# Keys and values summed in SBUF over eight rounds of two contraction tiles, in a diffusion block on eight cores

### What does this kernel compute?

```python
h   = rmsnorm(x, norm_g) * (1 + scale) + shift        # shift, scale, gate = silu(c) @ w_ada + b_ada
h_c = rmsnorm(ctx, norm_g) * (1 + scale_c) + shift_c  # the same with c_ctx
z = h @ w_in + b_in          # c_q 512, c_kv 512, k_pe 64, gate_a 1024, q_s 1024, k_s 256, v_s 256,
                             # gate_b 1024, mg_a 2048, mg_b 2048; of h_c only the keys and values
q_mla = (rmsnorm(c_q) @ w_uq)            # 8 heads, 128 + 64 rotary
kv    = (rmsnorm(c_kv) @ w_ukv)          # 8 heads, 128 keys + 128 values; k_pe is shared, rotary
a = softmax(q_mla k_all / sqrt(192)) v_all                     # 512 latent + 256 context keys
b = softmax([window |i-j| <= 128, context, sink]) v            # 16 heads of 64, 4 kv heads
y_a = (a * silu(gate_a)) @ w_branch_a
y_b = (b * silu(gate_b)) @ w_branch_b
out = (sigmoid(mg_a) * y_a + sigmoid(mg_b) * y_b) @ w_out
return rmsnorm(x + gate * out, final_g)
```

### What was edited?

The stream is in eight rounds. Round m brings four shift units (256 features), one unit with the 256 window keys and 256 window values together (ksv), one ckv unit, four scale units and, from the second round on, four units of the gate chunk before. Two contraction tiles of h are made in a round. The keys and values of a round are eight jobs of TensorE: two for the window keys, two for the window values, one for kpe (its weights stand in SBUF of their own from the start) and three for ckv, each over both contraction tiles of the round, in one of three pairs of PSUM banks. VectorE adds each job's result to sums in SBUF, the first round with the bias. The jobs stand every second step from step 11, from the 49th on every third step. The high part of h is kept for three rounds only, the low part takes the place of x. The splits of weights have four buffers. x is loaded as a whole ahead of the stream, its squares are summed over tiles by TensorE with a matrix of ones, and scale and shift are applied by ScalarE. The small tables come in fewer loads, and biases have two slots. The stream has 302 units, gb and qs stand ahead of ga, and the eighth gate chunk stands behind mg. Attention and what follows is as before but for its steps, by a few.

```diff
+ROUNDS = KT // 2
 STREAM = []
-for _n in range(4):
-    if _n > 1:
-        STREAM += [("ckv", 0, 2 * _n - 3)]
-    STREAM += [("shift", _n, a) for a in range(8)]
-    if _n:
-        STREAM += [("ckv", 0, 2 * _n - 2)]
-    STREAM += [("scale", _n, a) for a in range(8)]
-for _n in range(3):
-    STREAM += [("ckv", 0, 5 + _n)] + [("gate", _n, a) for a in range(8) if _n < 2]
-STREAM += [("cq", 0, a) for a in range(2)] + [("kpe", 0, 0)] + [("cq", 0, a) for a in range(2, 8)]
-for _n in range(8):
-    STREAM += [("ks", 0, _n) if _n < 4 else ("vs", 0, _n - 4)]
-    STREAM += [(("gb", "ga")[_n // 4], _n // 2 % 2, 4 * (_n % 2) + a) for a in range(4)]
-    if 4 <= _n < 7:
-        STREAM += [("uq", _n - 4, a) for a in range(2)]
-for _kind, _chunks, _units in (("qs", range(2), 8), ("mg", range(8), 8), ("wb", range(4), 4), ("wa", range(4), 4),
-                               ("wo", range(4), 8)):
-    for c in _chunks:
-        STREAM += [(_kind, c, a) for a in range(_units)]
-        if _kind == "mg" and c in (3, 6):
-            STREAM += [("gate", 2 + (c > 3), a) for a in range(8)]
+for _m in range(ROUNDS):
+    STREAM += run_of("shift", _m, 4) + [("ksv", 0, _m), ("ckv", 0, _m)] + run_of("scale", _m, 4)
+    if _m:
+        STREAM += run_of("gate", _m - 1, 4)
+STREAM += run_of("cq", 0, 8) + run_of("gb", 0, 8) + run_of("gb", 1, 8) + run_of("qs", 0, 8) + run_of("qs", 1, 8)
+STREAM += run_of("uq", 0, 2) + run_of("ga", 0, 4) + run_of("uq", 1, 2) + run_of("ga", 0, 8, 4) + run_of("uq", 2, 2) + run_of("ga", 1, 8)
...
+JOBS = 8
+KPE_JOB, CKV_JOB = 4, 5
+N_JOBS = ROUNDS * JOBS
+JOB0 = 11
+def job_step(j):
+    lead = min(j, 48)
+    return JOB0 + 2 * lead + 3 * (j - lead)
...
+plan(1, "rstd")
+for _k in range(6):
+    plan(1, "xn", _k)
...
+for _m in range(ROUNDS):
+    for _k in (2 * _m, 2 * _m + 1):
+        _s = last_unit("scale", _m) + 4 + _m if _m else last_unit("scale", 0)
+        plan(_s, "h", _k)
+        plan(_s, "h_lo", _k, dve=_m > 0)
+        if _k + 6 < KT:
+            plan(_s + 2, "xn", _k + 6)
+    for _kind, _free in (("ksv", KPE_JOB - 1), ("ckv", JOBS - 1)):
+        _u = AT[_kind, 0, _m]
+        plan(_u + 1 if _m < 2 else max(_u - 2, job_step(JOBS * (_m - 2) + _free) + 2), "split", _u)
+plan(6, "kpe_w")
+plan(14, "consts")
+for _j in range(N_JOBS):
+    plan(job_step(_j), "job", _j, dve=1)
...
-RAWS, WS = 12, 2
+RAWS, WS, HS = 12, 4, 3
...
+        def job_banks(j):
+            return 2 * (j % 3)
+        def job_out(j):
+            m, i, b = j // JOBS, j % JOBS, job_banks(j)
+            if i < KPE_JOB:
+                dst = (k_raw, v_f)[i // 2][:, i % 2, :].rearrange("p (b n) -> p b n", n=HALF)
+                return dst, ps[:, b:b + 2, 0:HALF]
+            if i == KPE_JOB:
+                return kpe_acc[:, :], two_banks(b)[:, 0:TOK]
+            t = 2 * (i - CKV_JOB)
+            return ckv[:, t:t + 2, :], ps[:, b:b + 2, :]
...
+            sp.dma_start(tables_in, ins["tables"]).then_inc(small_in, 16)
             for g in range(4):
                 ks = slice(4 * g, 4 * g + 4)
-                sp.dma_start(x_main[:, ks, :], ins["x_main"][:, ks, :]).then_inc(x_in[g], 16)
-                sp.dma_start(x_rest[:, ks, :], ins["x_rest"][:, ks, :]).then_inc(x_in[g], 16)
-                load(1 + g)
-                for dst, name in consts[4 * g:4 * g + 4]:
-                    sp.dma_start(dst, ins[name]).then_inc(const_in, 16)
-            for g in range(5, (U_END + 1) // 2):
+                sp.dma_start(x[:, ks, :], ins["x"][:, ks, :]).then_inc(x_in[g], 16)
+            for g in range(2):
+                load(g)
+            sp.dma_start(kpe_raw[:, :, :], ins["w_kpe"]).then_inc(kpe_in, 16)
+            for g in range(2, 6):
+                load(g)
+            for dst, name in ((blob[:, :], "blob"), (mask_f[:, :], "mask"), (kv_rows[:, :, :], "kv_rows"),
+                              (rope_own_t[:, :], "rope_own"), (q_g[:, :], "q_g")):
+                sp.dma_start(dst, ins[name]).then_inc(const_in, 16)
+            for g in range(6, U_END // 2):
...
+                if kind in MOD_KINDS:
+                    if a == 0:
                         pe.wait_ge(silu_ready, 1)
+                    wait_raw(u)
+                    for k in range(4):
+                        ins_ = mm(ps[32 * k:32 * k + 2, bank, 0:MC], silu_c[:, 4 * a + k, :], raw[:, u % RAWS, k * MC:k * MC + MC],
+                                  start=a == 0, stop=a == 3)
...
+            def job(j):
+                m, i, b = j // JOBS, j % JOBS, job_banks(j)
+                if j >= 3:
+                    pe.wait_ge(kv_out, j - 2)
+                else:
+                    pe.wait_ge(x_root, 2)
                 if i == 0:
+                    wait_split(pe, AT["ksv", 0, m])
+                elif i == KPE_JOB:
+                    pe.wait_ge(kpe_w_ready, 1)
+                elif i == CKV_JOB:
+                    wait_split(pe, AT["ckv", 0, m])
+                wk = split_of(AT["ksv" if i < KPE_JOB else "ckv", 0, m])
+                for kk in range(2):
+                    if i == 0:
+                        pe.wait_ge(h_lo, 2 * m + kk + 1)
+                    h = (hi[:, m % HS, kk, :], lo[:, 2 * m + kk, :])
+                    if i < KPE_JOB:
+                        col = kk * N + i * P
+                        for half in range(2):
+                            rows = slice(WIN0 + half * HALF, WIN0 + half * HALF + HALF)
+                            for n, (x_part, w_part) in enumerate(PASS):
+                                ins_ = mm(ps[:, b + half, 0:HALF], wk[:, w_part, col:col + P], h[x_part][:, rows],
+                                          start=kk == 0 and n == 0, stop=kk == 1 and n == 2)
+                    elif i == KPE_JOB:
+                        both = kpe_w[:, 2 * m + kk, :, :].rearrange("p l n -> p (l n)")
+                        for n in range(2):
+                            for half, rows in enumerate((slice(0, N), slice(N, TOK))):
+                                ins_ = mm(two_banks(b)[:, rows], both, h[n][:, rows], start=kk == 0 and n == 0, stop=kk == 1 and n == 1)
+                    else:
+                        for t in range(2):
+                            rows = slice((2 * (i - CKV_JOB) + t) * P, (2 * (i - CKV_JOB) + t) * P + P)
+                            for n, (x_part, w_part) in enumerate(PASS):
+                                ins_ = mm(ps[:, b + t, :], h[x_part][:, rows], wk[:, w_part, kk * N:kk * N + N],
+                                          start=kk == 0 and n == 0, stop=kk == 1 and n == 2)
+                ins_.then_inc(kv_full, 1)
...
+            pe.wait_ge(const_made, 1)
+            for k in range(KT):
+                pe.wait_ge(squared, k + 1)
+                mm(ps[:, 0, :], ones[:, :], sq[:, k % 2, 0:N], start=k == 0, stop=k == KT - 1)
+                mm(ps[:, 1, 0:CTX], ones[:, :], sq[:, k % 2, N:TOK], start=k == 0, stop=k == KT - 1).then_inc(sq_summed, 1)
             for u, (kind, c, a) in enumerate(STREAM):
+                if not is_kv(u):
+                    chunk_unit(u, kind, c, a).then_inc(w_used, 1)
...
+                act.wait_ge(x_in[k // 4], 16)
+                if k >= 2:
+                    act.wait_ge(sq_summed, k - 1)
+                act.activation(sq[:, k % 2, :], x[:, k, :], ACT.Square).then_inc(squared, 1)
+            act.wait_ge(sq_summed, KT)
+            act.activation(rstd[:, 0:N], ps[:, 0, :], ACT.Sqrt, scale=1.0 / D, bias=eps_c).then_inc(x_root, 1)
+            act.activation(rstd[:, N:TOK], ps[:, 1, 0:CTX], ACT.Sqrt, scale=1.0 / D, bias=eps_c).then_inc(x_root, 1)
...
+                        m = i // 2
+                        act.wait_ge(x_normed, i + 1)
+                        act.wait_ge(scale_ready, m + 1)
+                        if m >= HS:
+                            act.wait_ge(kv_full, JOBS * (m - HS + 1))
+                        for cols, v in ((slice(0, SEQ), 0), (slice(SEQ, TOK), 1)):
+                            n = edge(act.activation(x[:, i, cols], x[:, i, cols], ACT.Identity, bias=shift[:, i, v:v + 1], scale=scale1[:, i, v:v + 1]))
+                        act.wait_ge(scalar_step, n)
+                        act.copy(own[:, i, :], x[:, i, OWN0:OWN0 + OWN])
+                        act.copy(hi[:, m % HS, i % 2, :], x[:, i, :]).then_inc(h_hi, 1)
...
+                    elif stage == "xn":
+                        dve.wait_ge(x_rstd, 3)
+                        tt(x[:, i, :], x[:, i, :], rstd[:, :], ALU.mult).then_inc(x_normed, 1)
...
+                        tt(lo[:, i, :], x[:, i, :], f(hi[:, i // 2 % HS, i % 2, :]), ALU.subtract).then_inc(h_lo, 1)
...
+                    elif stage == "job":
+                        dst, src = job_out(i)
+                        dve.wait_ge(kv_full, i + 1)
+                        if i >= JOBS:
+                            dve.wait_ge(kv_out, i - JOBS + 1)
+                            tt(dst, src, dst, ALU.add).then_inc(kv_out, 1)
+                        elif i >= CKV_JOB:
```

(179 more changed lines are left out.)

527 lines of the change are left out of this document (153 added, 374 removed).

### What did one profiled run look like?

How to read it: one execution, slowest core, us unless ns; L and a number is a source line. 1 busy time by engine, 2 the same in 40 slices (tenths; PEclk the granted TensorE clock), 3 DMA queues, 4 the chain that set the end, 5 groups by cost and what they waited for, 6 DMA issues and landing times.

```text
span 605.5 us, 7959 instructions; the slowest of 8 cores (594.1 to 605.5 us)
## 1 busy us (share of the span) xinstructions
PE 486.7 (80%) x2608; PEld 265.1 (44%) x2608; DVE 249.9 (41%) x412; ACT 123.5 (20%) x240; POOL 71.8 (12%) x69
## 2 busy tenths in 40 slices
PE   1124668898889899999997898989999999987661
PEld 0001133455455577775673464545554555322110
DVE  1332443342635152433343646675337124643313
ACT  0422221131222131321112223432213110000001
POOL 0000153342635211211110000000000000000000
PEclk9999759999899899999999999999999999979997
DMA  8999988969768973677799999999989999999981
GB/s 214 296 309 323 344 301 266 299 209 332 253 232 252 332 250 140 218 287 225 275 331 314 336 321 310 334 341 344 331 244 314 331 341 341 294 339 342 347 312 37
DMA packets 27302, 174.99 MB, mean 289 GB/s; under 512 B 4224, under 2 KB 4608, under 8 KB 7040
## 3 DMA queue, kind: packets, MB, share of 16 engines
q1 hardware_dynamic: 25616, 167.28, 82.4%
q10 hardware_dynamic: 1648, 7.21, 4.3%
HBM read 173.95 MB, written 0.52 MB: 288 GB/s over the span
## 4 chain that ended last, share of the span: by engine, by line
PE 58%; DMA 20%; DVE 6%; SPq 6%; issue 4%; ACT 3%; POOL 2%; DVEq 0%; ACTq 0%; POOLq 0%
DMA raw<-in_stream 18%; PE ps L552 17%; PE ps L575 12%; PE ps L600 5%; PE ps L536 4%; PE ps L601 4%; SPq L491 3%; PE ps L653 3%; PE ps L664 3%; PE ps L588 2%; POOL w_ckv L506 2%; DMA bias_bc<-in_bias_bc 1%; PE ps L802 1%; PE ps L713 1%; SPq L477 1%
## 5 line engine op out<-in xcount | busy, mean ns | idle before, releaser
L552 PE MATMUL ps<-raw,own 128*64 128x512 f32 x480 | 114.9, 604 | 0.0
L536 PE MATMUL ps<-raw,small 128*2 128x512 f32 x384 | 58.5, 699 | 52.0 <-DMA raw<-in_stream 52.0
L552 PEld LDWEIGHTS ps<-raw,own 128*64 128x64 f32 x480 | 29.6, 136 | 47.8 <-issue 45.4
L552 PE MATMUL ps<-raw,m_F 128*64 128x512 f32 x128 | 31.2, 602 | 15.3 <-DMA raw<-in_stream 15.3
L536 PEld LDWEIGHTS ps<-raw,small 128*2 128x2 f32 x384 | 6.1, 82 | 80.4 <-issue 80.1
L575 PE MATMUL ps<-w_ckv,main_hi 128*128 128x512 f32 x120 | 41.2, 426 | 0.0
L600 PE MATMUL ps<-main_hi,w 128*128 128x320 f32 x128 | 37.7, 317 | 0.0
L601 PE MATMUL ps<-main_hi,w 128*128 128x256 f32 x128 | 35.0, 281 | 0.0
L506 POOL TENSOR_TENSOR w<-raw,w 128x448 fp32r<-128x448 f32 x11 | 19.0, 1731 | 104.5 <-ACT w L837 104.5
L575 PEld LDWEIGHTS ps<-w_ckv,main_hi 128*128 128x128 f32 x120 | 22.7, 200 | 15.0 <-issue 10.9
L1031 DVE TENSOR_TENSOR w<-raw,w 128x576 fp32r<-128x576 f32 x11 | 8.3, 757 | 45.9 <-ACT w L837 45.9
(11 more groups left out here) (242 smaller groups left out, 812.3 us busy)
## 6 DMA issues: line engine op xcount, KB each, us to landing
raw<-in_stream SPq DMA_DIRECT2D x151, 1024.0 KB, 11.0
x_main<-in_x_main SPq DMA_DIRECT2D x4, 1280.0 KB, 15.8
w_uk<-in_w_uk ACTq DMA_DIRECT2D x1, 2048.0 KB, 11.2
w_uv<-in_w_uv ACTq DMA_DIRECT2D x1, 2048.0 KB, 13.8
bias_bc<-in_bias_bc ACTq DMA_DIRECT2D x15, 128.0 KB, 8.2
x_rest<-in_x_rest SPq DMA_DIRECT2D x4, 256.0 KB, 19.3
x_own<-in_x_own ACTq DMA_DIRECT2D x1, 512.0 KB, 10.3
fin_g<-in_final_g ACTq DMA_DIRECT2D x1, 512.0 KB, 14.1
```

The lines of the kernel that those rows point to most:

```text
L536: ins_ = mm(ps[row:row + 2, bank, :], silu_c[:, k, :], raw[:, (u - 1 + k % 4 // 2) % RAWS, k % 2 * N:k % 2 * N + N], start=k < 4, stop=k > ...
L552: ins_ = mm(ps[row:row + OWN, bank, :], tokens[:, k, :], raw[:, u % RAWS, k % 2 * N:k % 2 * N + N], start=k < 2, stop=k >= 2 * UNITS_OF[ki ...
```

### How fast was the old version?

| | |
|---|---|
| time, median of 2 runs | 604.1 us (604.06 to 604.14) |
| profiled execution, its own time | 607.1 us |
| span of the profiled core (slowest of 8, 594.1 to 605.5) | 605.5 us |
| TensorE busy | 486.7 us (80%) |
| VectorE busy | 249.9 us (41%) |
| ScalarE busy | 123.5 us (20%) |
| GpSimd busy | 71.8 us (12%) |
| read from HBM | 173.95 MB, 288 GB/s over the span |

### What did the forecast say?

Loads, then TensorE were taken to bound the kernel up to the middle, DMA the end. First job at 52 us, rounds of 162 and about 82, unit 155 near 300, remaining loads and tail to 563, waits 8: 571 us (552 to 593).

### What happened to the run time?

Run time went up by 1.8%.

| | kernel before | changed kernel |
|---|---|---|
| time, median | 604.4 us (10 runs) | 615.2 us (11 runs) |
| ratio to the kernel before, 95% interval | | 1.0175 (1.015 to 1.0199) |
| span of the profiled core | 605.5 us | 612.6 us |
| TensorE busy | 486.7 us | 520.5 us |
| VectorE busy | 249.9 us | 283.0 us |

The change made the kernel slower by 1.75%: clear of the noise, as the interval lies above 1, but less than 2%. The forecast was 571 us, with a range of 552 to 593.

A forecast was written before the change was run, and what follows sets the result against it.

The forecast's parts named there:

- The head: Before the first key job: x and the first eleven units load in about 45 us; job starts at 52 us, 31 us sooner.
- The squares: Sums of squares of x on TensorE before the keys: 25 to 45 us for sixteen tiles, mostly under the loads.
- The rounds: Key/value matmuls plus modulation units from 52 us on: 25 to 27 us for sixteen units, six such rounds 162 us.
- Emptying 64 jobs from PSUM: VectorE's work inside rounds, about 14 of 26 us busy with all its work; waits there add some 8 us.
- The last two rounds: Final key/value rounds, with 48 plain units at 0.9 us: about 82 us, putting unit 155 near 300 us.
- The lead: At unit 155 of the stream: changed kernel near 300 us, kernel before near 340.
- The rest of the stream: After unit 155: 147 units and 6.5 MB of tables at 330 GB/s, less ring's lead, plus 25 us tail: 563.
- The other side: In each round TensorE waits 5 us for the chain to h and PSUM slots; lower clock, 612 us; over 2% slower 0.07.

### Why was the prediction wrong?

The main cause of the measured outcome: the changed kernel is 38 us ahead at unit 160 of the stream and loses 44 us in the next 32 units, because the small work that prepares attention now stands behind the last key job, and its transposes (four sets of the latent keys, two of q) and the four qabs (q times the key weights) stand between the tiles of windowed attention. Each is a round trip from TensorE over ScalarE and VectorE, most of them over one buffer in PSUM, and TensorE, which works in order, waits while the ring of loads is full. Two comparisons show it from both sides. With the transposes, the rotation of q and the qabs put at these places in the kernel before, and nothing else changed, it was slower by 2.9% (623.8 us). With the keys ended sooner and the same work put ahead of the softmax tiles, the changed kernel went from 1.0175 to 0.992 of the kernel before; with the keys ended sooner alone it took 1.0144. With two or three steps between the round trips instead of one or two, the uq units (weights of q) earlier and the rounds of the keys denser, it took 592.4 us, 0.972.

Point by point:

- **The head.** It was said that the keys could start at 52 us instead of 83, with x loaded first. Nearly right: 56.7 us, and TensorE's wait for stream loads ahead of modulation fell from 52.0 to 7.2 us. The squares took 24 us on TensorE and ended at 36.8, and the reciprocal of the norm took 5.0 us of VectorE before the first normed tile.
- **The rounds.** It was said that a round takes 25 to 27 us and six of them 162. Right: the window job that opens round seven began at 223.1 us, 166 us after the first. Emptying 64 jobs from PSUM did not hold TensorE: in the stretch 75 to 135 us it was busy throughout, at a granted clock of 1.00, with loads at 328 to 336 GB/s.
- **The last two rounds.** They were priced at 82 us, to unit 155 at 300 us. Unit 155 ended at 317.4, so they took 94 us, 12 too many; the rest of the 17 us comes from the head and the rounds. At 225 us TensorE waited 3.6 us for the last tiles of h before the first unit that needs all of them, and ran at 1.2 GHz for some units after it (3.68 us for two units that take 1.94 elsewhere).
- **The lead.** About 40 us near unit 155 were forecast, and 35.0 were measured there and 37.7 at unit 160, as the kernel before was slower up to there too than taken (352.4 us instead of 340 at unit 155). In size this step held, partly by that luck. But the lead was not like for like: the kernel before had by then paid for the transposes and qabs (12.7 us of matmuls) and the changed kernel had not. Moving only this work behind that point in the kernel before made its first window scores start 9.8 us sooner.
- **The rest of the stream.** This is the step that failed. It was said that from unit 155 on the loads set the pace: 263 us to the end. The changed kernel took 295 us from there. From unit 160 it took 287 and the kernel before 242. The pace of the loads was carried over from the kernel before without asking what else stands in that stretch. In it the transposes and qabs were done by step 159; in the changed kernel they begin at step 163. The forecast had no term for them: not for TensorE's work (2.0 us for each qabs at the higher clock, 0.9 for each set of transposes of the latent keys), not for the round trips, and not for the clock. The loads show the price: from 330 to 420 us they stood idle for 39 us, where in the kernel before they ran at shares of 0.91 to 1.01.
- **The other side.** The strongest way to a slower kernel was named as waits of 5 us in each round for the chain from the modulation row to h and for the PSUM slots, 612 us. The time came close by luck, the way was wrong: from the start of the first job to 223 us TensorE waited 6.7 us in all, 3.7 of them for loads.
- **How one could have seen it.** In the middle of the kernel before TensorE was full while loads moved 165 GB/s, and this was read as lost load time only. It also says that TensorE had work of its own while the small stages of other engines went by: among the matmuls of the window keys and values, 6.6 us for a unit of values, the rotary key and the keys were turned and the first gates made, and TensorE waited 5.5 us in all from 225 to 363 us. A change that finishes this work sooner takes the cover away. That this cover is what hid the small work is read from the traces, not tried.

The distance between round trips is not the whole of it. In the kernel before, the transposes and qabs stood only one or two steps apart, behind the last window-value matmul (320 to 359 us), and TensorE waited just 5.5 us there, at a granted clock of 1.00. VectorE and ScalarE had at that time neither the norm, the rotations of the keys nor the softmax in their order. In the changed kernel they had all of these around the same work. Which of the neighbours costs most was not separated; moving the norm and the split of the rotary key alone out of the way gave 612.3 us, 0.8% less.

The 44 us can be split from the two traces: TensorE waited 23.8 us for other engines instead of 5.5, and was busy 71.5 us instead of 46.2. Of these 25 us about 11 are the moved work and about 14 the lower clock, an estimate from the durations of the same matmuls in the kernel before and the granted clock of 0.81 against 1.00. The lower clock is no cause by itself: in the stretch 330 to 345 us it was 0.57, right behind a pause of 10.7 us. No run takes these parts one by one. Open too is how much of the gain of the fastest run comes from the distance, how much from the place of the uq units and how much from the denser rounds, which all changed together.

### What carries over to other kernels?

When a long, independent piece of matmul work is moved ahead, ask what was hidden behind it. Follow the work behind it to its first step after the change, count the round trips between engines that now stand close together and what else those engines have in their order there, and put the in-order engine's next independent work between them. A lead measured in the middle of a stream is worth nothing until what each kernel still owes at that point has been listed and the stretch behind it priced with the new order of work.

### What did the runs show of the hardware that was not expected?

A single pause costs more than its length. Behind the 10.7 us pause the four matmul records of a unit took 1.98 us instead of 1.08, and behind one of 4.8 us the same again (granted clock 0.77 in the stretch 360 to 375 us). Two shorter ones were followed by it too: 1.98 us for a unit just behind a pause of 2.35 us that ended at 380.0, and 3.65 us instead of 1.89 for a qabs right behind one of 2.10 us that ended at 411.6 (granted clock 0.77 and 0.71 in those stretches). The 16 pairs of float32 matmuls with a matrix of ones, which were expected to cost up to 45 us at the slow rate, went over to the fast one after the third: 2.04 us for 512 columns at first, 0.86 to 0.89 in the chain from there on.
